# A selection loop whose threshold bounds and converted level bits move from SBUF to PSUM

## The diff under test

Two small tiles, `bound` and `level_bits`, are no longer allocated in SBUF. They are slices of the second bank of PSUM, which holds index dots before the search and attention logits after it. All instructions stay as they were: `bound` is written by six pairs of short operations ahead of the loop and read by L833, and `level_bits` is written by L835 and read by L838.

```diff
-    count, bound, wanted, sign = column("count"), column("bound"), column("wanted"), column("sign")
-    level, missed, level_bits = column("level"), column("missed"), column("level_bits", I32)
+    count, wanted, sign = column("count"), column("wanted"), column("sign")
+    level, missed = column("level"), column("missed")
     above, top8, lowest, inverse = column("above"), column("top8", n=8), column("lowest", n=6), column("inverse", n=8)
     bits = level[:, :].bitcast(I32)
+    bound = c.psum[:, 512:518]
+    level_bits = c.psum[:, 520:526].bitcast(I32)
```

## The program it belongs to

```python
dots = jnp.einsum('bthd,bsd->bths', qi, ki, preferred_element_type=jnp.float32)
score = jnp.einsum('bths,bth->bts', jax.nn.relu(dots), wi.astype(jnp.float32) * IDX_SCALE)
score = jnp.where(admissible[None], score, -jnp.inf)
_, sel = lax.top_k(score, n_sel)
...
probs = jax.nn.softmax(logits, axis=-1).astype(v.dtype)
out = jnp.einsum('btcgk,btkcd->btcgd', probs, v_sel)
```

## Baseline

| what | before |
|---|---|
| median of 3 runs | 3289.69 us (3287.46 to 3293.42) |
| the profiled execution, time | 3293.85 us |
| the profiled execution, span | 3292.1 us |
| TensorE matmul busy | 3108.2 us (94%) |
| VectorE busy | 1554.4 us (47%) |
| ScalarE busy | 887.2 us (27%) |
| GpSimd busy | 1021.8 us (31%) |
| chain that ended last, by engine | PE 88%, DVE 6%, issue 2%, ACT 2% |
| the largest DVE line of that chain | L828, the counts of the search, 2% |
| search loop, from its first count to its end | 202.7 to 332.6 us of the span |

### Profiler output for the unedited kernel

The page is one execution under the profiler, slowest core; times in us unless marked ns, Lnnn a source line. Parts: engine busy times, 40 slices in busy tenths (PEclk is TensorE's granted clock), DMA queues, the critical chain, the costliest instruction groups (busy, mean ns, idle before and its releaser), DMA issues.

```text
span 3292.1 us, 49272 instructions
## 1 busy us (share of the span) xinstructions
PE 3108.2 (94%) x19621; PEld 2902.7 (88%) x19621; DVE 1554.4 (47%) x2889; ACT 887.2 (27%) x1921; POOL 1021.8 (31%) x495
## 2 busy tenths in 40 slices
PE   7897899989989999999999999998998999999996
PEld 7587677777989999999988999976798999999996
DVE  2589675444544333343363555565454433334335
ACT  2356354434110011100133445454401011110112
POOL 2123000024543343333333222212445343333432
PEclk8998599989999999999999999998999999999998
DMA  2121000012221111111012111111222111111101
GB/s 84 32 53 52 0 1 1 1 52 65 66 83 45 38 51 45 50 45 38 26 46 70 49 42 48 49 40 58 65 85 59 45 45 51 45 45 45 45 7 53
DMA packets 209371, 149.73 MB, mean 45 GB/s; under 512 B 28914, under 2 KB 195764, under 8 KB 209236
## 3 DMA queue, kind: packets, MB, share of 16 engines
q1 hardware_dynamic: 209236, 147.85, 15.1%
HBM read 128.09 MB, written 19.73 MB: 45 GB/s over the span
## 4 chain that ended last, share of the span: by engine, by line
PE 88%; DVE 6%; issue 2%; ACT 2%; POOL 1%; DMA 1%; POOLq 0%; SPq 0%; ACTq 0%; DVEq 0%
PE psum L152 48%; PE psum L2033 15%; PE psum L1637 6%; PE psum L613 5%; PE psum L579 3%; PE psum L594 3%; DVE junk L828 2%; PE psum L1225 2%; PE psum L1199 2%; PE psum L1213 1%; PE psum L534 1%; PE psum L548 1%; PE psum L1174 0%; PE psum L1591 0%; DMA x_nat<-in_x_prompt_dram 0%
## 5 line engine op out<-in xcount | busy, mean ns | idle before, releaser
L152 PE MATMUL psum<-x_hi,w_hi 128*128 128x352 f32 (+1 forms) x3192 | 1041.4, 326 | 40.1 <-ACTq L2176 23.2
L152 PE MATMUL psum<-x_lo,w_hi 128*128 128x352 f32 (+1 forms) x3192 | 1028.0, 322 | 0.0
L152 PE MATMUL psum<-x_hi,w_lo 128*128 128x352 f32 (+1 forms) x3192 | 1027.9, 322 | 0.0
L121 POOL TENSOR_TENSOR w_hi<-w_raw,zeros 128x1024 fp32r<-128x1024 f32 (+1 forms) x209 | 381.9, 1827 | 1549.6 <-PE psum L152 957.8
L152 PEld LDWEIGHTS psum<-x_hi,w_hi 128*128 128x128 f32 (+1 forms) x3192 | 601.7, 189 | 42.8 <-ACTq L2176 23.8
L152 PEld LDWEIGHTS psum<-x_lo,w_hi 128*128 128x128 f32 (+1 forms) x3192 | 602.8, 189 | 0.5
L152 PEld LDWEIGHTS psum<-x_hi,w_lo 128*128 128x128 f32 (+1 forms) x3192 | 601.5, 188 | 0.5
L123 POOL TENSOR_TENSOR w_lo<-w_raw,w_hi 128x1024 fp32r<-128x1024 f32 (+1 forms) x209 | 491.8, 2353 | 16.4
L2286 DVE TENSOR_TENSOR gate<-psum,gate 128x352 f32<-128x352 f32 x120 | 63.0, 525 | 756.9 <-PE psum L152 756.9
L2033 PE MATMUL psum<-h_hi,w_hi 128*128 128x352 f32 x1056 | 340.8, 323 | 1.3 <-DVE h_lo L2308 1.0
L2033 PE MATMUL psum<-h_lo,w_hi 128*128 128x352 f32 x1056 | 338.3, 320 | 0.0
(11 more groups left out here) (465 smaller groups left out, 4157.0 us busy)
## 6 DMA issues: line engine op xcount, KB each, us to landing
w_raw<-in_ffn_w_dram SPq DMA_DIRECT2D x132, 512.0 KB
w_raw<-in_b_w_in_dram SPq DMA_DIRECT2D x24, 512.0 KB
w_raw<-in_ple_w_gate_dram SPq DMA_DIRECT2D x16, 512.0 KB
x_nat<-in_x_prompt_dram SPq DMA_DIRECT2D x8, 512.0 KB, 3.8
w_raw<-in_a_w_in_dram SPq DMA_DIRECT2D x8, 512.0 KB
w_raw<-in_a_w_in_dram SPq DMA_DIRECT2D x16, 256.0 KB
x_rows<-x_rows SPq DMA_DIRECT2D x8, 512.0 KB, 2.6
out_new_b_v_prompt_dram<-valsB SPq DMA_DIRECT2D x8, 512.0 KB, 3.4
```

The costliest lines, as they stand in the source:

```text
L121: nc.gpsimd.tensor_tensor(c.w_hi[s][:, 0:kc], c.w_raw[s][:, 0:kc], zero, ALU.add).then_inc(c.split[s], 1)
L152: last = c.nc.tensor.matmul(out, w, x, start=(n == 0), stop=(n == 3 * len(terms) - 1))
```

## On the chip

Change in run time: -0.41%.

| what | before | after |
|---|---|---|
| median of 14 runs of each, taken together | 3293.36 us (3283.55 to 3295.59) | 3279.99 us (3268.79 to 3284.82) |
| ratio | 1 | 0.9959, 95% interval 0.9949 to 0.9969 |
| profiled execution, span | 3292.1 us | 3278.7 us |
| search loop, first count to last update of the level | 202.7 to 332.6: 129.9 us | 201.3 to 318.8: 117.5 us |

The kernel is 13.4 us faster (10 to 17 us by the interval). The two profiled executions, 3293.85 and 3280.49 us, lie within 0.5 us of their medians. Of the 13.4 us between the two profiled spans, 129.9 - 117.5 = 12.4 us lie in the loop. The loop began 1.4 us earlier (202.7 against 201.3), and what follows it took 0.4 us longer (2959.5 against 2959.9 us).

The account below looks back on a forecast made before the run. The prediction took VectorE's chain to bound the search loop and TensorE the rest. From 16.1 us of stalls it held back 2 us, giving 14 us off: 3276 us, range 3268 to 3288 us.

Parts of the forecast that it names:

- The main cause: In the search loop, VectorE's three short operations stall beside GpSimd: busy 31.9 us against 15.8 us undisturbed, 16.1 us lost.
- The path to the end: From 202.7 to 332.6 us VectorE bounds the loop and TensorE waits; a microsecond off the loop comes off the end.
- The conversion: L835 in the search loop, input staying in SBUF, would stop stalling when writing to PSUM; least certain of the three.
- The lock: In the loop, VectorE and GpSimd block each other over SBUF operands; L835 took 1.75 us, ending as the split began.
- The price of PSUM: PSUM operands in the three loop operations cost little: about 0.17 us of fixed cost, as much as they take now.
- slower outcome: Loop stalls stay; each of 93 operations pays another 0.07 us, about 6.5 us: 3296 us. Over 0.2% slower: chance 0.04.
- what is held back: 2 us kept from the loop's 16.1 us, for PSUM operands and ScalarE's possible wait for projection pieces in some steps.
- one stalling operation taking over most of the loss: If L835 alone still stalls in the loop, it takes over most of the others' stalls; about 5 us gained.

## Looking back

### Why the prediction was right, and where its steps were off

**The main cause.** In the kernel before, VectorE's three short operations at the end of each search step stalled beside GpSimd's weight splits. Undisturbed they take 0.17 us; beside a split they took up to 2.24 us and ended with it. In all this cost 16.6 us of a loop of 129.9 us. With the two tiles in PSUM all 93 of them take 0.17 us or less, and the loop takes 117.5 us. Two things show that it is the split and the operands' place together: with the tiles left in SBUF and the splits cut to an eighth, the operations beside short splits took at most 0.42 us, while those beside the two full-size units stalled 1.70 to 2.19 us again; and with only one tile moved, the operation whose operands all stayed in SBUF was the one that stalled.

**The path to the end.** The prediction held that a microsecond off the loop comes off the end, as TensorE had finished its projections and waited. Between the two profiled executions it did: 12.4 us of the 13.4 us between the spans are the loop's, and what follows it took 2959.5 us before and 2959.9 us after. The whole times of the other kernels bear it out only in part. With the bounds alone moved the loop lost 9.8 us and the kernel 5.9 to 14.1 us by its interval; with short splits it is 8.7 us against 3.6 to 11.2 us. But with the level bits alone moved the loop lost 11.1 us and the kernel 0.7 to 10.2 us, and with both tiles moved and shorter projection pieces 16.7 us against 6.2 to 15.4 us. Where the rest went stays open: the stretch after the loop varies (below), and in those runs the kernel before, by its median 9.4 us faster than in the runs of the result, was not profiled.

**The conversion.** The least certain step was that the conversion of the level bits, whose input stays in SBUF, would stop stalling when it writes to PSUM. It never stalled in 31 steps: 168 ns on average. The Trainium skill's page "VectorE: DVE Perf Modes", section "Mode 2×_2P — use both read ports for one tensor", says that this mode, in which one tensor is read through both ports, needs a single-source operation and SBUF. The trace agrees with a lock that this operation needs only in that mode: with the bounds alone in PSUM, and the conversion writing to SBUF, it took 387 ns on average, and 168 ns when it wrote to PSUM.

**The lock.** The Trainium skill's page "SBUF — State Buffer", section "SBUF: two separate sides", describes the port pair shared by VectorE and GpSimd as an exclusive lock that operations with two SBUF inputs, or in a two-port mode, need for their whole length. This trace agrees for VectorE's side: 0.93 and 2.24 us in place of 0.17, each ending with a split. That GpSimd is held in turn does not show in the loop: with the bounds alone in PSUM a split that started 0.02 us after the update, whose inputs lie in SBUF, took 2.42 us, as such splits do. The same page of the Trainium skill, section "Who interferes with whom", excepts the form of tensor_scalar that writes an accumulator; here too the 124 counts of the loop were not held up, at most 1.01 us for 768 columns in either kernel.

**The price of PSUM.** Expected to be little, it is nothing that shows: 161, 168 and 165 ns with PSUM operands against 166 to 167 ns undisturbed before. The 0.07 us more for each operation, by which the prediction reckoned its slower outcome, is shown by no run.

**The step that was mis-sized: what is held back.** The prediction took 2 us off its gain for the price of PSUM and for ScalarE's wait for projection pieces, which left 14 us. The wait alone came to 4.2 us. A step undisturbed takes 3.65 us, but TensorE needs some 3.8 us for the 24 matmuls of a piece, and ScalarE drains a piece in each of 27 steps. As long as VectorE stalled, the pieces were ready in time: ScalarE waited for one once, 0.8 us. Without stalls it waited 25 times and TensorE set the pace. When the pieces were cut to 16 matmuls in the changed kernel, VectorE's wait vanished and the loop took 113.2 us. That the total was still met within a microsecond, 13.4 against 14, was partly luck: the stalls were 16.6 us in place of the 16.1 us reckoned, and the profiled execution started its loop 1.4 us earlier, which the change did not cause. The time itself, 3279.99 us, stands 4 us above the 3276 us forecast, inside the range of 3268 to 3288 us; 3.7 us of that are the start of the sum, as the kernel before took 3293.36 us in all its runs and not the 3289.69 us of the first three.

**The step that failed: one stalling operation taking over most of the loss.** The prediction said that with only the conversion still stalling, the other two's stalls would mostly pass to it and about 5 us would be gained. With the bounds alone in PSUM that case was run: the conversion stalled by 6.8 us of the 16.6 us, and the loop gained 9.8 of the 12.4 us. Two reasons show in the trace. First, splits come in pairs 0.08 us apart, and an operation freed at the end of the first can start ahead of the second; the long stalls of 2.24 us came when an operation with SBUF operands missed that gap. Second, the loop falls into step with the splits, which follow TensorE's pieces: 

```profile
292.96 1.89 POOL L121 TENSOR_TENSOR w_hi<-w_raw,zeros 128x1024 fp32r<-128x1024 f32 x1 [7.05 <-PE psum L549]
...
294.24 0.64 DVE L836 TENSOR_SCALAR level_bitsA<-missedA 128x6 int32<-128x6 f32 x1
...
304.41 1.89 POOL L121 TENSOR_TENSOR w_hi<-w_raw,zeros 128x1024 fp32r<-128x1024 f32 x1 [7.05 <-PE psum L549]
...
305.69 0.64 DVE L836 TENSOR_SCALAR level_bitsA<-missedA 128x6 int32<-128x6 f32 x1
```

This is the timeline of the kernel with only the bounds in PSUM. Splits and stalled conversions both recur after 11.45 us: three steps of 3.65 us and about half a microsecond of stall, which is TensorE's pace for the three pieces of a unit. A stall of that size costs little, since without it VectorE would wait for TensorE: the 6.8 us of stalls made the loop only 2.6 us longer than the 117.5 us of the loop without any.

### What to carry to other kernels

When a short VectorE operation has a few long instances, set them beside GpSimd's timeline: if they end with a GpSimd operation, one operand in PSUM, or the output of a plain tensor_scalar there, can take the stall away, as it did here at no price that showed. Before counting the stalls as gain, look for the engine whose pace comes next: here 16.6 us of stalls gave 12.4 us, because TensorE needed only about 0.15 us more a step than VectorE. When one engine sets the pace of another, part of a stall is hidden, so moving half of the operands can bring most of the gain.

### What the runs showed that was not expected

The stretch after the loop varied with TensorE's clock, and by about as much as the change brought. TensorE ran out of projections before the loop ended, and its granted clock then fell to 0.5 of full speed (the 1.2 GHz level); it stayed there through the first attention steps, although TensorE was busy again. Windows of the changed kernel (us, busy of PE, PEld, DVE, ACT and POOL, granted clock, DMA):

```profile
296.00:304.40 8.40, 8.37 (x53) 8.08 (x51) 7.73 (x25) 5.42 (x10) 1.46 (x1) 1.00 0.19 65
304.40:310.00 5.60, 0.49 (x4) 0.30 (x4) 5.30 (x18) 4.89 (x9) 4.25 (x2) 0.93 0.01 1
310.00:327.00 17.00, 0.00 (x0) 0.00 (x0) 16.10 (x48) 4.61 (x9) 0.00 (x0) 0.50 0.09 31
327.00:381.00 54.00, 53.57 (x220) 38.53 (x220) 30.97 (x118) 21.44 (x57) 0.00 (x0) 0.50 0.00 0
```

The mean clock of the 80 us after the loop and the time from the loop's end to the end of the span were 0.58 and 2959.5 us before, 0.61 and 2959.9 us after, 0.67 and 2953.9 us with the bounds alone, 0.62 and 2959.1 us with the level bits alone, 0.67 and 2953.9 us with short splits, and 0.77 and 2948.0 us with shorter pieces. So up to 12 us of a kernel's time go with how long this half clock lasts. Before and after stand within 0.4 us here, which is why the gain between these two executions is the loop's. It also blurs the whole times of the experiments: the level bits alone shortened the loop by 11.1 us, and the medians differ by 2.8 us. That the clock makes this difference is argued from the six traces and was not tested by itself; nor was what sets the length of the half clock.
